# Expert rows moved by pairs: one indirect gather for two items, one indirect store for each

## The chip, the cores and the metric

The kernel runs on one core of a Trainium2 chip. The metric is the device time of one launch in microseconds; 1227.3 us is the median of three runs of the kernel before (1226.41 to 1228.67).

## What is computed

One encoder layer on 512 tokens of width 1024, all in float32. A mixer (one wide input projection, a short gated convolution, a 31-tap convolution, chunked spatial gating, three sigmoid gates, an output projection) is added to x, and a mixture of experts follows, in which each token picks one of 4 groups and then 2 of the group's 8 experts. A last RMSNorm ends it. The part that matters here, cut from the reference:

```
top_logit, top_idx = lax.top_k(exp_logits, TOP_K)            # TOP_K = 2
expert = (g_idx[:, None] * EXPERTS_PER_GROUP + top_idx).reshape(-1)
xb = h_pad[slot_tok].reshape(n_blocks, MOE_BLOCK, d)         # the rows of each expert
yb = (silu(xe @ w1[e]) * (xe @ w3[e])) @ w2[e]               # for every block
y = segment_sum(yb * slot_w[:, None], slot_tok, ...)[:t]
```

So there are 512 x 2 = 1024 rows of 1024 numbers (4 KB) that go through an expert, and 32 experts whose weights (4 MB for w1 and w3, 2 MB for w2) are each read once.

## The kernel before

The five engines run programs written by hand, and semaphores alone order them. The first half of the kernel is the mixer, on TensorE with each operand split in a high and a low part. It is not touched. Then:

**Routing** (L1216 to L1318, on VectorE, in order; `step` waits for each result before the next). From the logits it finds each token's two experts, counts tokens per expert with two small products, and cuts each expert's tokens into *items* of 64 slots (`SLOTS`), 36 items with these inputs, filled from slot 0 up. An item belongs to one expert; two items make a pair. `is_item` (52 columns, `RUN`, one for each item) and `is_q` (64 columns, one for each slot) mark where every token lands, and a product of them on TensorE (L504) gives the list of rows, 64 slots by 52 items: a token number in a filled slot, plus 512 for a second choice. From it come `row_x` (what to gather; an empty slot is cut down to the last token, so that it gathers something) and `row_y` (where to store; an empty slot has a row of its own behind the real ones). Then VectorE makes the table `tab` (L1298 to L1311): number of pairs, and for each item its weight buffer and turn. `tab_ready` is set after it, and TensorE, ScalarE, POOL and SyncE read their loop counts from the table.

**Gather.** POOL copies an item's column of `row_x` (L887) and issues an indirect DMA (L880) of 64 rows from the normalised tokens in DRAM into half of the tile `xg`. Two such gathers fill `xg` for a pair. TensorE waits for `tab_ready`, then for the gather, and turns `xg` round by eight transposes (L518); VectorE scales them into `xgT`.

**Loop over items** (TensorE). `up` (L524): 8 steps of k, for each two products into the two halves of a bank. ScalarE and VectorE make the activation, TensorE turns it round (L569), `down` (L533) multiplies by w2, ScalarE copies the result to `ey` (L771): slots in partitions 0 to 63 hold the first half of each row, 64 to 127 the second. After the `up` of a pair's second item TensorE transposes the rows of the next pair.

**Store.** POOL waits for `ey`, copies the item's rows of `row_y` (L913) and issues two indirect DMAs (L904), each of up to 64 half rows. Where an item has at most 32 tokens (`less`, six VectorE steps from L1333), stores, and gathers from the third pair on, move 32 rows in place of 64. The rows in DRAM (`ys`) are read back at the end (L324), weighted and added.

**Weights.** SyncE streams them through three buffers. It loads a buffer again when TensorE has got through the item that ends the expert in it: the first half of w13 after half of `up` (`m13_half`, L305), the second half after all of it, w2 after `down`. Three experts are loaded ahead of the loop.

Of the kernel before, what the change touches and what calls it, by code (L numbers as in the profile page):

```python
# [19 lines left out]
F32 = mybir.dt.float32  # L20
F32R = mybir.dt.float32r
I32 = mybir.dt.int32
U32 = mybir.dt.uint32
# [17 lines left out]
RUN = ITEMS + 4  # L41
RING = 3
# [24 lines left out]
def build(nc, xT, stream, params, wsT, bs, wr, rbias, gfin, w13, w2, consts, out):  # L67
    with ExitStack() as ctx:
# [6 lines left out]
        def at(name, shape, dt, offset):  # L75
            return nc.alloc_sbuf_tensor_at(name, shape, dt, offset=base + offset)
# [101 lines left out]
        filled = small_tile("filled", [P, RUN])  # L178
        past = small_tile("past", [P, RUN])
        row_y = small_tile("row_y", [P, RUN, 2], U32)  # L180
        row_x = small_tile("row_x", [P, RUN], U32)
        reach = small_tile("reach", [P, E])
        lessf = small_tile("lessf", [P, RUN])
        less = small_tile("less", [P, RUN], I32)
        item_rows = [small_tile(f"item_rows{s}", [SLOTS, 2], U32) for s in range(2)]
        next_rows = [small_tile(f"next_rows{s}", [SLOTS, 1], U32) for s in range(2)]
# [6 lines left out]
        is_q = at("is_q", [P, 2 * TT, SLOTS], F32, R9)  # L193
        is_item = at("is_item", [P, 2 * TT, RUN], F32, R9 + 4 * KB)
# [14 lines left out]
        ys = nc.dram_tensor("ys", [2 * T + RUN * SLOTS, D], F32, kind="Internal").ap()  # L209
# [3 lines left out]
        def bank(name, shape):  # L213
# [22 lines left out]
            value_scaled""".split()  # L236
# [95 lines left out]
        def _(pe):  # L332
# [170 lines left out]
            for a in range(2 * TT):  # L503
                last = nc.tensor.matmul(st[1][0:SLOTS, 0:RUN], is_q[:, a, :], is_item[:, a, :],  # L504
                                        start=(a == 0), stop=(a == 2 * TT - 1))
            last.then_inc(S["rows_ps"], 1)
# [45 lines left out]
            pe.wait_ge(S["xg_ld"], 32)  # L552
            rows_T()
            with pe.Fori(0, pairs) as i:
                for s in range(2):
                    n = 2 * i + s
                    turn = pe.value_load(tab[0:1, ds(n + T_TURN, 1)], min_val=16, max_val=16 * TURNS)
                    turn13 = pe.snap(turn * 2)
                    buf = pe.value_load(tab[0:1, ds(n + T_BUF, 1)], min_val=0, max_val=RING - 1)

                    pe.wait_ge(S["xgT_ready"], i + 1)
                    by_buffer(buf, turn13, w13_ld, up, s)
                    if s == 1:

                        pe.wait_ge(S["xg_ld"], i * 32 + 64)
# [10 lines left out]
        def _(act):  # L576
# [198 lines left out]
            with act.Fori(1, pairs) as i:  # L775
                for s in range(2):
                    item(s, 2 * i + s, 32 * i)
# [9 lines left out]
        def _(pool):  # L787
# [88 lines left out]
            def half_empty(n):  # L876
                return pool.value_load(less[0:1, ds(n, 1)], min_val=0, max_val=1) == 1

            def fetch_rows(s, rows):
                nc.gpsimd.indirect_dma_start(  # L880
                    xg[s * SLOTS:s * SLOTS + rows, :], None, hs[:, :],
                    bass.IndirectOffsetOnAxis(ap=next_rows[s][0:rows, :], axis=0),
                    bounds_check=T - 1).then_inc(S["xg_ld"], 16)

            def rows_of(n, s):

                nc.gpsimd.tensor_copy(next_rows[s][:, :], row_x[0:SLOTS, ds(n, 1)]).then_inc(S["x_rows"], 1)  # L887
                pool.wait_ge(S["x_rows"], n + 1)
                pool.sem_inc(S["x_fetch"], 1)

            def fetch_pair(i):

                short = [half_empty(2 * i + s) for s in range(2)]
                pool.wait_ge(S["xgT_ps"], i)
                for s in range(2):
                    rows_of(2 * i + s, s)
                    with pool.If(short[s]):
                        fetch_rows(s, SLOTS // 2)
                    with pool.Else():
                        fetch_rows(s, SLOTS)  # L900

            def store_rows(s, rows):
                for j in range(2):
                    nc.gpsimd.indirect_dma_start(  # L904
                        ys_halves, bass.IndirectOffsetOnAxis(ap=item_rows[s][0:rows, j:j + 1], axis=0),
                        ey[s][j * SLOTS:j * SLOTS + rows, :], None,
                        bounds_check=2 * (2 * T + RUN * SLOTS) - 1).then_inc(y_st[s], 16)

            def store(n, s):

                short = half_empty(n)
                pool.wait_ge(S["y_copied"], n + 1)
                nc.gpsimd.tensor_copy(item_rows[s][:, :], row_y[0:SLOTS, ds(n, 1), :].rearrange("p a j -> p (a j)"))\  # L913
                    .then_inc(S["y_rows"], 1)
                pool.wait_ge(S["y_rows"], n + 1)
                pool.sem_inc(S["y_store"], 1)
                with pool.If(short):
                    store_rows(s, SLOTS // 2)
                with pool.Else():
                    store_rows(s, SLOTS)  # L920

            pool.wait_ge(S["rows_stored"], 16 * TT)
# [4 lines left out]
            for n in range(4):  # L927
                if n == 2:
                    pool.wait_ge(S["xgT_ps"], 1)
                rows_of(n, n % 2)  # L930
                fetch_rows(n % 2, SLOTS)
            pool.wait_ge(S["rows_ready"], 2)
            pool.wait_ge(S["tab_ready"], 1)
            pairs = pool.value_load(tab[0:1, T_N:T_N + 1], min_val=PAIRS_MIN, max_val=ITEMS // 2)
            with pool.Fori(0, pairs) as i:
                store(2 * i, 0)
                fetch_pair(i + 2)
                store(2 * i + 1, 1)
            stored = pool.snap(pairs * 32)
            loaded = pool.snap(pairs * 32 + 64)  # L940
# [11 lines left out]
        def _(dve):  # L952
# [273 lines left out]
            V.memset(lessf[:, ITEMS:], 1.0).then_inc(S["preset_done"], 1)  # L1226
            dve.wait_ge(S["preset_done"], 5)
# [32 lines left out]
            for shift in (1, 2, 4, 8, 16):  # L1260
# [9 lines left out]
            marks = scr[:, 0:8 * (RUN - 1)].rearrange("p (a i) -> p a i", a=8)  # L1270
            pos8, item8, q8, value8 = (a[:, :, :].rearrange("p k t -> p (k t)") for a in (posf, pitem, pq, value))
            step(STT(marks, over(cst[:, C_ITEM + 1:C_ITEM + RUN], [P, 8, RUN - 1], 1), float(SLOTS),
                     over(pos8, [P, 8, RUN - 1], 2), ALU.mult, ALU.is_le))
            step(V.tensor_reduce(item8, marks, AX.X, ALU.add))
            step(STT(q8, item8, -float(SLOTS), pos8, ALU.mult, ALU.add))

            step(TTo(value8, cst[:, C_TOK:C_TOK + 8], pos8, ALU.subtract))
            step(TTo(is_item[:, :, :], over(cst[:, C_ITEM:C_ITEM + RUN], [P, 8, RUN], 1), over(item8, [P, 8, RUN], 2),
                     ALU.is_equal))
            step(TTo(is_item[:, :, :], is_item[:, :, :], over(value8, [P, 8, RUN], 2), ALU.mult))  # L1280
            step(TTo(is_q[:, :, :], over(cst[:, C_Q:C_Q + SLOTS], [P, 8, SLOTS], 1), over(q8, [P, 8, SLOTS], 2),
# [6 lines left out]
            part = slice(0, SLOTS)  # L1288
            step(TTo(filled[part, :], st[1][part, 0:RUN], cst[part, C_SLOT:C_SLOT + RUN], ALU.add))

            step(TS(past[part, :], filled[part, :], float(T), -float(T), ALU.is_ge, ALU.mult))
            step(TTo(past[part, :], past[part, :], filled[part, :], ALU.add))
            step(TS(row_x[part, :], past[part, :], float(T - 1), None, ALU.min))
            dve.sem_inc(S["rows_ready"], 1)

            for j in range(2):
                step(TS(row_y[part, :, j], filled[part, :], 2.0, float(j), ALU.mult, ALU.add))
# [35 lines left out]
            step(STT(reach[:, :], istart, float(SLOTS), count, ALU.mult, ALU.add))  # L1333
            step(TS(reach[:, :], reach[:, :], -float(SLOTS // 2), None, ALU.add))
            step(STT(owner, over(cst[:, C_ITEM:C_ITEM + ITEMS], [P, ITEMS, E], 2), float(SLOTS),
                     over(reach[:, :], [P, ITEMS, E], 1), ALU.mult, ALU.is_ge))
            step(V.tensor_reduce(lessf[:, 0:ITEMS], owner, AX.X, ALU.add))
            step(TTo(lessf[:, 0:ITEMS], lessf[:, 0:ITEMS], itemf[:, :], ALU.subtract))
            step(V.tensor_copy(less[:, :], lessf[:, :]))
            dve.sem_inc(S["rows_ready"], 1)  # L1340
# [101 lines left out]
```

## Time and profile before

| | |
|---|---|
| median of three runs | 1227.3 us |
| the profiled execution | 1224.88 us |
| its span, first to last instruction | 1223.1 us |
| PE, DVE, ACT, POOL busy | 1093.1, 457.6, 286.8, 462.0 us |
| mean granted TensorE clock | 0.956 |
| moved by DMA | 289.2 MB |

PE is TensorE's products and PEld its weight loads, DVE is VectorE, ACT ScalarE, POOL GpSimd, SP SyncE; a trailing q marks an engine's queue of instructions that aren't counted as busy. A tile's name stands as out<-in. Times in the trace are in microseconds from the span's start.

### The profile page before, as it was taken

The page shows a single profiled execution, that of the slowest core. Times are in us where ns is not written, and L with a number is a line of the kernel's source. Part 1 is how long each engine was busy: PE and PEld are TensorE (multiplying, and loading weights), DVE is VectorE, ACT ScalarE, POOL GpSimd, SP SyncE. Part 2 cuts the span into 40 slices and gives each one's busy share as a digit, 9 for nine tenths or more (in the row PEclk, how much of TensorE's full clock was granted, in tenths as well). Part 3 has the DMA queues.
Part 4 walks back from the last instruction along what each step waited for, and adds up shares of the span by engine and source line. Part 5 has one row for each costly group of instructions (what it writes and reads, how often), then busy time and mean ns, then how long its engine had stood idle before and what let it go on. Part 6 is the DMA issues. An engine that isn't in the chain of part 4 may idle for free.

```text
span 1223.1 us, 14611 instructions
## 1 busy us (share of the span) xinstructions
PE 1093.1 (89%) x4844; PEld 683.3 (56%) x4845; DVE 457.6 (37%) x705; ACT 286.8 (23%) x362; POOL 462.0 (38%) x460
## 2 busy tenths in 40 slices
PE   7999999999999999999996488888888888888780
PEld 4888888888788888888874233333332333333220
DVE  5999997644465055411214600011000100010005
ACT  5322332223454244322323001011101110010002
POOL 4544566556783455444430222222222222222120
PEclk8999999999999999999998699999999999999895
DMA  6222222222232232232297499999999999999975
GB/s 222 77 96 104 103 103 83 89 103 103 88 118 70 103 143 97 103 106 76 102 392 284 155 389 409 394 401 400 408 391 389 402 409 409 405 412 413 408 283 213
DMA packets 31752, 289.20 MB, mean 236 GB/s; under 512 B 4704, under 2 KB 4848, under 8 KB 12400
## 3 DMA queue, kind: packets, MB, share of 16 engines
q1 hardware_dynamic: 25856, 271.03, 56.5%
q0 software_dynamic: 5872, 17.85, 4.0%
q8 instruction: 14, 0.23, 0.1%
q14 instruction: 10, 0.08, 0.0%
HBM read 278.25 MB, written 10.62 MB: 236 GB/s over the span
## 4 chain that ended last, share of the span: by engine, by line
PE 79%; DVE 6%; DMA 5%; issue 4%; POOL 3%; ACT 3%; SPq 0%; POOLq 0%; DVEq 0%; ACTq 0%
PE mm L524 19%; PE mm L339 15%; PE mm L338 15%; PE mm L340 14%; PE mm L533 11%; DMA ew<-in_w 3%; POOL w_lo L794 2%; PE st L569 1%; DVE eup L1346 1%; DVE eact L1348 1%; ACT esig L764 1%; ACT eactT L766 1%; POOL sqv_sum L836 1%; DMA xt<-in_xT 1%; PE st L456 1%
## 5 line engine op out<-in xcount | busy, mean ns | idle before, releaser
L794 POOL TENSOR_TENSOR w_lo<-w_raw,w_hi 128x512 fp32r<-128x512 f32 x216 | 281.7, 1336 | 241.6 <-ACT w_hi L584 241.6
L524 PE MATMUL mm<-ew,xgT 128*64 128x512 f32 x1152 | 258.9, 602 | 5.7 <-DMA ew<-in_w 3.9
L338 PE MATMUL mm<-h_hi,w_hi 128*128 128x512 f32 x576 | 225.4, 391 | 0.0
L339 PE MATMUL mm<-h_lo,w_hi 128*128 128x512 f32 x576 | 224.3, 389 | 0.0
L340 PE MATMUL mm<-h_hi,w_lo 128*128 128x512 f32 x576 | 224.3, 389 | 0.0
L524 PEld LDWEIGHTS mm<-ew,xgT 128*64 128x64 f32 x1152 | 86.0, 139 | 172.4 <-issue 166.4
L1346 DVE TENSOR_TENSOR eup<-mm,esig 128x256 f32<-128x256 f32 x36 | 15.3, 425 | 440.2 <-ACT esig L764 440.2
L533 PE MATMUL mm<-ew,eactT 128*64 128x512 f32 x576 | 149.4, 666 | 28.6 <-ACT eactT L766 28.6
L1035 DVE SCALAR_TENSOR_TENSOR tr<-zb_pad,par,tr 128x512 f32<-128x512 f32 x232 | 154.8, 746 | 0.0
L584 ACT ACTIVATE w_hi<-w_raw 128x2048 fp32r<-128x2048 f32 x54 | 103.2, 1912 | 115.6 <-PE mm L340 109.2
L338 PEld LDWEIGHTS mm<-h_hi,w_hi 128*128 128x128 f32 x576 | 108.1, 188 | 23.4 <-issue 0.7
L339 PEld LDWEIGHTS mm<-h_lo,w_hi 128*128 128x128 f32 x576 | 108.1, 188 | 23.2 <-issue 0.7
L340 PEld LDWEIGHTS mm<-h_hi,w_lo 128*128 128x128 f32 x576 | 108.1, 188 | 22.7
L533 PEld LDWEIGHTS mm<-ew,eactT 128*64 128x64 f32 x576 | 43.8, 152 | 111.1 <-issue 111.1
L913 POOL COPY item_rows<-row_y 64x2 uint32 x36 | 6.5, 181 | 227.3 <-ACT ey L771 227.3
L904 POOL DMA_INDIRECT ys<-ey,item_rows x72 | 65.2, 906 | 46.8 <-issue 25.8
L764 ACT ACTIVATE esig<-mm 128x256 f32<-128x256 f32 x36 | 13.8, 384 | 254.4 <-PE mm L524 254.4
L771 ACT ACTIVATE ey<-mm 128x512 f32<-128x512 f32 x36 | 21.5, 597 | 166.5 <-PE mm L533 166.5
L880 POOL DMA_INDIRECT xg<-hs,next_rows x40 | 39.4, 985 | 39.4 <-POOL next_rows L887 25.6
L569 PE MATMUL st<-cst,eact 128*128 128x128 f32 x72 | 15.8, 301 | 31.9 <-DVE eact L1348 31.9
L1161 DVE TENSOR_TENSOR sig<-mm,sig 128x512 f32<-128x512 f32 x16 | 11.1, 692 | 87.0 <-PE mm L340 87.0
L887 POOL COPY next_rows<-row_x 64x1 uint32 (+1 forms) x40 | 8.9, 223 | 90.0 <-PE tr L518 82.6
(261 smaller groups left out, 1186.5 us busy)
## 6 DMA issues: line engine op xcount, KB each, us to landing
ew<-in_w SPq DMA_DIRECT2D x96, 2048.0 KB, 24.9
w_raw<-in_stream SPq DMA_DIRECT2D x54, 1024.0 KB, 4.8
got<-ys SPq DMA_DIRECT2D x8, 512.0 KB, 6.8
w_raw<-in_stream SPq DMA_DIRECT2D x4, 512.0 KB, 8.8
xt<-in_xT SPq DMA_DIRECT2D x4, 512.0 KB, 8.6
x1T<-in_xT POOLq DMA_DIRECT2D x1, 2048.0 KB, 10.4
hs<-h SPq DMA_DIRECT2D x4, 512.0 KB, 5.4
out_dram<-x_tok SPq DMA_DIRECT2D x4, 512.0 KB, 2.6
```

The lines of the kernel that those rows point to most:

```text
L338: nc.tensor.matmul(acc[:, :], w_hi[s][:, j, k, :], hi[:, k, :], start=(k == 0), stop=False)
L339: nc.tensor.matmul(acc[:, :], w_hi[s][:, j, k, :], lo[:, k, :], start=False, stop=False)
L340: last = nc.tensor.matmul(acc[:, :], w_lo[s][:, j, k, :], hi[:, k, :], start=False, stop=(k == K - 1))
L524: last = nc.tensor.matmul(mm[s][0][j * SLOTS:(j + 1) * SLOTS, :], xgT[:, k, s * SLOTS:(s + 1) * SLOTS], ew13[w][:, k, j, :], start=(k == 0 ...
L533: last = nc.tensor.matmul(mm[s][1][j * SLOTS:(j + 1) * SLOTS, :], eactT[s][:, c % 2, (c // 2) * SLOTS:(c // 2 + 1) * SLOTS], ew2[w][:, c, ...
L569: last = nc.tensor.transpose(st[s][:, c * P:(c + 1) * P], eact[s][:, c * P:(c + 1) * P], ident)
L584: A(w_hi[s][:, :, :, :], w_raw[s][:, :, :, :], ACT.Copy).then_inc(S["w_hi_ready"], 1)
L794: last = TTo(w_lo[s][:, :, at_k, :], w_raw[s][:, :, at_k, :], w_hi[s][:, :, at_k, :].bitcast(F32), ALU.subtract)
L880: nc.gpsimd.indirect_dma_start(xg[s * SLOTS:s * SLOTS + rows, :], None, hs[:, :], bass.IndirectOffsetOnAxis(ap=next_rows[s][0:rows, :], ax ...
L904: nc.gpsimd.indirect_dma_start(ys_halves, bass.IndirectOffsetOnAxis(ap=item_rows[s][0:rows, j:j + 1], axis=0), ey[s][j * SLOTS:j * SLOTS + ...
L1035: STT(conv_acc[s], z, w, conv_acc[s], ALU.mult, ALU.add).then_inc(S["tap_done"], 1)
L1346: TTo(eup[s][:, :], mm[s][0][:, 0:FF // 2], esig[s][:, :], ALU.mult).then_inc(S["eup_ready"], 1)
```

## The change

A pair's rows are gathered by one indirect DMA of 128 rows, and an item's result is stored by one of 128 half rows. Empty slots now carry an index beyond the bounds check, and the DMA is told to pass over those; `ys` keeps only the 1024 real rows, and `xg` is cleared once. The half-empty cases (`less`, the branches on POOL) go.

The lists are made by pairs: `is_q` has 128 columns, `is_item` 26 (`RUNS`), and the product on TensorE has 128 slots by 26 pairs. A second group of products makes the list for the stores, in which partition j x 64 + q stands for half j of slot q. The first two gathers take their rows straight from `row_x`.

```
             for a in range(2 * TT):
-                last = nc.tensor.matmul(st[1][0:SLOTS, 0:RUN], is_q[:, a, :], is_item[:, a, :],
+                last = nc.tensor.matmul(st[1][:, 0:RUNS], is_q[:, a, :], is_item[:, a, :],
                                         start=(a == 0), stop=(a == 2 * TT - 1))
+            last.then_inc(S["rows_ps"], 1)
+            for s in range(2):
+                at_s = slice(s * SLOTS, (s + 1) * SLOTS)
+                for a in range(2 * TT):
+                    for j in range(2):
+                        last = nc.tensor.matmul(mm[1][1][j * SLOTS:(j + 1) * SLOTS, s * RUNS:(s + 1) * RUNS],
+                                                is_q[:, a, at_s], is_item[:, a, :],
+                                                start=(a == 0), stop=(a == 2 * TT - 1))
             last.then_inc(S["rows_ps"], 1)
...
-            pe.wait_ge(S["xg_ld"], 32)
+            pe.wait_ge(S["xg_ld"], 16)
...
+            def fetch_rows(rows):
                 nc.gpsimd.indirect_dma_start(
-                    xg[s * SLOTS:s * SLOTS + rows, :], None, hs[:, :],
-                    bass.IndirectOffsetOnAxis(ap=next_rows[s][0:rows, :], axis=0),
-                    bounds_check=T - 1).then_inc(S["xg_ld"], 16)
+                    xg[:, :], None, hs[:, :], bass.IndirectOffsetOnAxis(ap=rows, axis=0),
+                    bounds_check=T - 1, oob_is_err=False).then_inc(S["xg_ld"], 16)
...
+                nc.gpsimd.tensor_copy(item_rows[s][:, :], row_y[:, s, ds(i, 1)]).then_inc(S["y_rows"], 1)
                 pool.wait_ge(S["y_rows"], n + 1)
                 pool.sem_inc(S["y_store"], 1)
-                with pool.If(short):
-                    store_rows(s, SLOTS // 2)
-                with pool.Else():
-                    store_rows(s, SLOTS)
+                nc.gpsimd.indirect_dma_start(
+                    ys_halves, bass.IndirectOffsetOnAxis(ap=item_rows[s][:, :], axis=0), ey[s][:, :], None,
+                    bounds_check=4 * T - 1, oob_is_err=False).then_inc(y_st[s], 16)
...
-            V.memset(lessf[:, ITEMS:], 1.0).then_inc(S["preset_done"], 1)
-            dve.wait_ge(S["preset_done"], 5)
+            for part, s in ((slice(0, SLOTS), 0), (slice(SLOTS, P), 1)):
+                TS(to_128[:, part], cst[:, C_Q:C_Q + SLOTS], float(s * SLOTS), None, ALU.add).then_inc(S["preset_done"], 1)
+                slots = cst[part, C_SLOT:C_SLOT + RUN].rearrange("p (i s) -> p s i", s=2)
+                V.tensor_copy(slot_of[part, :], slots[:, s, :]).then_inc(S["preset_done"], 1)
+                TS(half_of[part, :, :], slots, 2.0, float(s), ALU.mult, ALU.add).then_inc(S["preset_done"], 1)
+            dve.wait_ge(S["preset_done"], 10)
...
-            step(TTo(is_q[:, :, :], over(cst[:, C_Q:C_Q + SLOTS], [P, 8, SLOTS], 1), over(q8, [P, 8, SLOTS], 2),
+            step(TTo(is_q[:, :, :], over(to_128[:, :], [P, 8, P], 1), over(q8, [P, 8, P], 2),
                      ALU.is_equal))
...
-            step(TS(row_x[part, :], past[part, :], float(T - 1), None, ALU.min))
+            step(TTo(row_x[:, :], past[:, :], filled[:, :], ALU.add))
             dve.sem_inc(S["rows_ready"], 1)
 
-            for j in range(2):
-                step(TS(row_y[part, :, j], filled[part, :], 2.0, float(j), ALU.mult, ALU.add))
+            dve.wait_ge(S["rows_ps"], 2)
+            step(STT(row_y[:, :, :].rearrange("p s i -> p (s i)"), mm[1][1][:, 0:2 * RUNS], 2.0,
+                     half_of[:, :, :].rearrange("p s i -> p (s i)"), ALU.mult, ALU.add))
             step(V.tensor_reduce(itemf[:, :], owner, AX.X, ALU.add))
```

## Rows read from the trace of the kernel before

**Rows 1.** The page's 40 slices of the span: busy tenths of TensorE and the DMA engines.
```profile
PE   7999999999999999999996488888888888888780
...
DMA  6222222222232232232297499999999999999975
```
**Rows 2.** Chain of waits, start of the expert stage: start us, us, what.
```profile
677.54 1.96 PE st L504 x16
...
681.74 1.04 POOL xg L880
...
683.85 3.66 DMA xg<-hs,next_rows
...
687.55 1.98 PE tr L518 x8
...
691.38 9.51 PE mm L524 x32
```
**Rows 3.** Timeline, routing: start, us, engine, line, op, out<-in, shapes, count, idle before.
```profile
660.85 0.06 DVE L1226 MEMSET lessf<- 128x4 f32 x1
...
661.53 0.18 DVE L1230 RECIPROCAL small<-small 128x4 f32<-128x4 f32 x1 [0.62 <-ACT small L741]
...
673.85 0.58 DVE L1272 SCALAR_TENSOR_TENSOR scr<-cst,posf 128x408 f32<-128x408 f32 x1
...
676.73 0.69 DVE L1281 TENSOR_TENSOR is_q<-cst,pq 128x512 f32<-128x512 f32 x1
677.54 1.78 PEld L504 LDWEIGHTS st<-is_item,is_q 128*64 128x64 f32 x16 [7.30 <-DVEq L1283]
...
679.60 0.20 DVE L1289 TENSOR_TENSOR filled<-st,cst 64x52 f32<-64x52 f32 x1 [0.27 <-PE st L504]
...
680.29 0.18 DVE L1293 TENSOR_SCALAR row_x<-past 64x52 uint32<-64x52 f32 x1
...
681.08 1.75 DVE L1298 TENSOR_REDUCE itemf<-scr 128x48 f32<-128x1536 f32 x1
...
685.87 0.19 DVE L1311 TENSOR_SCALAR tab<-buff 128x48 int32<-128x48 f32 x1
...
687.55 1.57 PEld L518 LDWEIGHTS tr<-cst,xg 128*128 128x128 f32 x8 [8.23 <-DMA xg<-hs,next_rows]
```
**Rows 4.** Stretches of 5 us: length, engines' busy us (count), granted clock, DMA share, GB/s.
```profile
680.00:685.00 5.00, 0.00 (x0) 0.00 (x0) 4.54 (x11) 0.00 (x0) 2.43 (x4) 0.50 0.18 52
...
690.00:695.00 5.00, 3.62 (x10) 1.19 (x12) 4.86 (x7) 0.00 (x0) 3.45 (x3) 0.50 0.20 56
```
**Rows 5.** DMA view, 698 to 1137 us; last line: issues in the whole run.
```profile
q1 hardware_dynamic: 11279, 164.35, 93.2%
q0 software_dynamic: 4303, 11.54, 7.3%
...
ys<-ey,item_rows POOLq DMA_INDIRECT x64, 6.9
xg<-hs,next_rows POOLq DMA_INDIRECT x32, 9.1
...
ys<-ey,item_rows POOLq DMA_INDIRECT x72, 6.7
```
**Rows 6.** Who waited for whom, expert stage: total us, times, longest.
```profile
SPq L305 <- PE mm L524: 123.4, 29, 17.0
...
POOL item_rows L913 <- ACT ey L771: 214.1, 34, 12.8
```
**Rows 7.** Chain of waits, end of the expert stage.
```profile
1131.00 6.88 PE mm L524 x32
1137.90 41.26 DMA ew<-in_w
...
1194.65 0.37 POOL ys L904
...
1195.87 2.26 DMA ys<-ey,item_rows
```
**Rows 8.** TensorE's timeline after 1140 us; last line: L524's group in the page.
```profile
1147.69 10.02 PE L524 MATMUL mm<-ew,xgT 128*64 128x512 f32 x32 [3.50 <-DMA ew<-in_w]
...
1179.20 7.09 PE L524 MATMUL mm<-ew,xgT 128*64 128x512 f32 x32 [0.36 <-DMA ew<-in_w]
...
L524 PE MATMUL mm<-ew,xgT 128*64 128x512 f32 x1152 | 258.9, 602 | 5.7 <-DMA ew<-in_w 3.9
```

More of the change, by code:

```diff
@@ L41 @@
 RUN = ITEMS + 4
+RUNS = RUN // 2
 RING = 3
@@ L177, in build @@
         value = small_tile("value", [P, 2, TT])
[L178 to L186, printed above, removed]
+        filled = small_tile("filled", [P, RUNS])
+        past = small_tile("past", [P, RUNS])
+        row_y = small_tile("row_y", [P, 2, RUNS], U32)
+        row_x = small_tile("row_x", [P, RUNS], U32)
+        item_rows = [small_tile(f"item_rows{s}", [P, 1], U32) for s in range(2)]
+        next_rows = small_tile("next_rows", [P, 1], U32)
+        to_128 = small_tile("to_128", [P, P])
+        slot_of = small_tile("slot_of", [P, RUNS])
+        half_of = small_tile("half_of", [P, 2, RUNS])
         itemf = small_tile("itemf", [P, ITEMS])
@@ L192, in build @@
         tab = small_tile("tab", [P, E + 2 + 2 * ITEMS], I32)
-        is_q = at("is_q", [P, 2 * TT, SLOTS], F32, R9)
-        is_item = at("is_item", [P, 2 * TT, RUN], F32, R9 + 4 * KB)
+        is_q = at("is_q", [P, 2 * TT, P], F32, R9)
+        is_item = at("is_item", [P, 2 * TT, RUNS], F32, R9 + 4 * KB)
         T_END, T_N, T_TURN, T_BUF = 0, E, E + 2, E + 2 + ITEMS
@@ L207, in build @@
         hs = nc.dram_tensor("hs", [T, D], F32, kind="Internal").ap()
-        ys = nc.dram_tensor("ys", [2 * T + RUN * SLOTS, D], F32, kind="Internal").ap()
+        ys = nc.dram_tensor("ys", [2 * T, D], F32, kind="Internal").ap()
         ys_halves = ys.rearrange("r (j f) -> (r j) f", j=2)
@@ L235, in build @@
             rows_ready x_rows y_rows x_fetch y_store w_hi_half hp_hi_ready hp_lo_ready gate_scaled
-            value_scaled""".split()
+            value_scaled xg_clear""".split()
         S = {n: sem(n) for n in names}
@@ L563, in _ @@
                     if s == 1:
-                        pe.wait_ge(S["xg_ld"], i * 32 + 64)
+                        pe.wait_ge(S["xg_ld"], i * 16 + 32)
                         rows_T()
@@ L776, in _ @@
                 for s in range(2):
-                    item(s, 2 * i + s, 32 * i)
+                    item(s, 2 * i + s, 16 * i)
             for t in range(TT):
@@ L873, in _ @@
                     split(2 * i + (PGC + 2 + s), s)
-            def half_empty(n):
-                return pool.value_load(less[0:1, ds(n, 1)], min_val=0, max_val=1) == 1
-            def fetch_rows(s, rows):
+            def fetch_rows(rows):
                 nc.gpsimd.indirect_dma_start(
-                    xg[s * SLOTS:s * SLOTS + rows, :], None, hs[:, :],
-                    bass.IndirectOffsetOnAxis(ap=next_rows[s][0:rows, :], axis=0),
-                    bounds_check=T - 1).then_inc(S["xg_ld"], 16)
@@ L885, in rows_of @@
-            def rows_of(n, s):
-                nc.gpsimd.tensor_copy(next_rows[s][:, :], row_x[0:SLOTS, ds(n, 1)]).then_inc(S["x_rows"], 1)
-                pool.wait_ge(S["x_rows"], n + 1)
-                pool.sem_inc(S["x_fetch"], 1)
[L891 to L898, printed above, removed]
-                    with pool.Else():
-                        fetch_rows(s, SLOTS)
@@ L902, in store_rows @@
-            def store_rows(s, rows):
-                for j in range(2):
[L904 to L911, printed above, removed]
+                    xg[:, :], None, hs[:, :], bass.IndirectOffsetOnAxis(ap=rows, axis=0),
@@ L912, in store, with fetch_pair @@
+                    bounds_check=T - 1, oob_is_err=False).then_inc(S["xg_ld"], 16)
+            def fetch_pair(i):
+                pool.wait_ge(S["xgT_ps"], i)
+                nc.gpsimd.tensor_copy(next_rows[:, :], row_x[:, ds(i, 1)]).then_inc(S["x_rows"], 1)
+                pool.wait_ge(S["x_rows"], i - 1)
+                pool.sem_inc(S["x_fetch"], 1)
+                fetch_rows(next_rows[:, :])
+            def store(i, s):
+                n = 2 * i + s
                 pool.wait_ge(S["y_copied"], n + 1)
-                nc.gpsimd.tensor_copy(item_rows[s][:, :], row_y[0:SLOTS, ds(n, 1), :].rearrange("p a j -> p (a j)"))\
-                    .then_inc(S["y_rows"], 1)
+                nc.gpsimd.tensor_copy(item_rows[s][:, :], row_y[:, s, ds(i, 1)]).then_inc(S["y_rows"], 1)
@@ L915, in store @@
                 pool.wait_ge(S["y_rows"], n + 1)
                 pool.sem_inc(S["y_store"], 1)
-                with pool.If(short):
-                    store_rows(s, SLOTS // 2)
-                with pool.Else():
-                    store_rows(s, SLOTS)
+                nc.gpsimd.indirect_dma_start(
+                    ys_halves, bass.IndirectOffsetOnAxis(ap=item_rows[s][:, :], axis=0), ey[s][:, :], None,
+                    bounds_check=4 * T - 1, oob_is_err=False).then_inc(y_st[s], 16)
@@ L922, in _ @@
+            nc.gpsimd.memset(xg[:, :], 0.0).then_inc(S["xg_clear"], 1)
+            pool.wait_ge(S["xg_clear"], 1)
             pool.wait_ge(S["rows_stored"], 16 * TT)
@@ L924, in _ @@
             pool.wait_ge(S["rows_ready"], 1)
[L927 to L932, printed above, removed]
+            fetch_rows(row_x[:, 0:1])
+            pool.wait_ge(S["xgT_ps"], 1)
+            fetch_rows(row_x[:, 1:2])
             pool.wait_ge(S["tab_ready"], 1)
@@ L935, in _ @@
             with pool.Fori(0, pairs) as i:
-                store(2 * i, 0)
+                store(i, 0)
                 fetch_pair(i + 2)
-                store(2 * i + 1, 1)
-            stored = pool.snap(pairs * 32)
-            loaded = pool.snap(pairs * 32 + 64)
+                store(i, 1)
+            stored = pool.snap(pairs * 16)
+            loaded = pool.snap(pairs * 16 + 32)
             for s in range(2):
@@ L1268, in _ @@
             step(V.tensor_reduce(posf[:, :, :], ehots[:, :, :, :], AX.X, ALU.add))
-            marks = scr[:, 0:8 * (RUN - 1)].rearrange("p (a i) -> p a i", a=8)
+            marks = scr[:, 0:8 * (RUNS - 1)].rearrange("p (a i) -> p a i", a=8)
             pos8, item8, q8, value8 = (a[:, :, :].rearrange("p k t -> p (k t)") for a in (posf, pitem, pq, value))
-            step(STT(marks, over(cst[:, C_ITEM + 1:C_ITEM + RUN], [P, 8, RUN - 1], 1), float(SLOTS),
-                     over(pos8, [P, 8, RUN - 1], 2), ALU.mult, ALU.is_le))
+            step(STT(marks, over(cst[:, C_ITEM + 1:C_ITEM + RUNS], [P, 8, RUNS - 1], 1), float(P),
+                     over(pos8, [P, 8, RUNS - 1], 2), ALU.mult, ALU.is_le))
             step(V.tensor_reduce(item8, marks, AX.X, ALU.add))
-            step(STT(q8, item8, -float(SLOTS), pos8, ALU.mult, ALU.add))
+            step(STT(q8, item8, -float(P), pos8, ALU.mult, ALU.add))
             step(TTo(value8, cst[:, C_TOK:C_TOK + 8], pos8, ALU.subtract))
-            step(TTo(is_item[:, :, :], over(cst[:, C_ITEM:C_ITEM + RUN], [P, 8, RUN], 1), over(item8, [P, 8, RUN], 2),
+            step(TTo(is_item[:, :, :], over(cst[:, C_ITEM:C_ITEM + RUNS], [P, 8, RUNS], 1), over(item8, [P, 8, RUNS], 2),
                      ALU.is_equal))
-            step(TTo(is_item[:, :, :], is_item[:, :, :], over(value8, [P, 8, RUN], 2), ALU.mult))
-            step(TTo(is_q[:, :, :], over(cst[:, C_Q:C_Q + SLOTS], [P, 8, SLOTS], 1), over(q8, [P, 8, SLOTS], 2),
+            step(TTo(is_item[:, :, :], is_item[:, :, :], over(value8, [P, 8, RUNS], 2), ALU.mult))
+            step(TTo(is_q[:, :, :], over(to_128[:, :], [P, 8, P], 1), over(q8, [P, 8, P], 2),
                      ALU.is_equal))
@@ L1287, in _ @@
             dve.wait_ge(S["rows_ps"], 1)
[L1288 to L1292, printed above, removed]
-            step(TS(row_x[part, :], past[part, :], float(T - 1), None, ALU.min))
+            step(TTo(filled[:, :], st[1][:, 0:RUNS], slot_of[:, :], ALU.add))
+            step(TS(past[:, :], filled[:, :], float(T), -float(T), ALU.is_ge, ALU.mult))
+            step(TTo(row_x[:, :], past[:, :], filled[:, :], ALU.add))
             dve.sem_inc(S["rows_ready"], 1)
-            for j in range(2):
-                step(TS(row_y[part, :, j], filled[part, :], 2.0, float(j), ALU.mult, ALU.add))
+            dve.wait_ge(S["rows_ps"], 2)
+            step(STT(row_y[:, :, :].rearrange("p s i -> p (s i)"), mm[1][1][:, 0:2 * RUNS], 2.0,
+                     half_of[:, :, :].rearrange("p s i -> p (s i)"), ALU.mult, ALU.add))
             step(V.tensor_reduce(itemf[:, :], owner, AX.X, ALU.add))
@@ L1330, in _ @@
             rows(0)
[L1333 to L1340, printed above, removed]
             pairs = dve.value_load(tab[0:1, T_N:T_N + 1], min_val=PAIRS_MIN, max_val=ITEMS // 2)
```

## Prediction

> **What bounds the kernel now.** I read the page's slices first: up to about half of the span TensorE is at 9 with the DMA engines near 2, and from slice 24 to slice 38 TensorE is at 8 or 9 and the DMA engines at 9 [rows 1]. So the expert stage, which the change touches, has two full resources, and I had to find which of them ends last. I then read the chain of waits at the start of that stage [rows 2]: list products on TensorE (677.54), first gather issued (681.74), second gather landed (687.51), transposes, then the first expert products at 691.38. With the routing's timeline beside it [rows 3], the gather is seen to be late by little: the table of items is complete at 685.87 + 0.19 = 686.06, and TensorE waits for that too before its transposes. Third, the DMA view of 698 to 1137: hardware queue 93.2%, software queue 7.3% of 16 engines, so full [rows 5]. Fourth, who waits: SyncE's weight loads wait for TensorE to free a ring buffer (29 times in each of its three waits, of which one is shown), and POOL waits 214.1 us for results to store [rows 6]. Fifth, the chain at the end [rows 7] and TensorE's own timeline there [rows 8]: TensorE's first-layer products waited 3.9 us for weights in the whole run; 3.50 of it comes at 1144 and 0.36 at the last expert's weights, and the end follows them. So TensorE's chain and the weight traffic finish within about 4 us of each other. Two things follow. Whatever delays the first product delays both, since weights cannot be refilled before products free a buffer. And a lighter DMA load gives back only what TensorE waits: 3.50 + 0.36, and the 10.02 us that the pass after the wait took where the last took 7.09 (2.93 more): 6.8 us at most.
>
> **Start of the expert stage: the larger term.** Both groups of list products now stand ahead of the table, because VectorE takes its steps in order: it makes the gather's list, waits for the second group, makes the store's list, and only then begins the table with L1298. Before, there were 8 products, each two records: 16 weight loads of 128x64 in 1.78 us, 0.111 us each, and the last product ended 0.17 us after the loads [rows 2, 3]. With 26 columns to stream in place of 52 the loads are the longer part. The new first group has 16 loads of 128x128; the nearest row is the transposes' 8 such loads in 1.57 us [rows 3], 0.196 each, so 3.1 us. The second has 2 x 8 x 2 products, 64 loads of 128x64: 64 x 0.111 = 7.1 us. The granted clock there was 0.50, the 1.2 GHz level, from 680 to 685 as well as in the first products' stretch from 690 to 695 [rows 4], and I take the level to stay.
> The lists begin where they did: VectorE's four passes over 408 or 416 elements (0.58 us, first row L1272) become 200 or 208 and save some 0.2 each by the slope to the 512-element L1281 (0.69), and that last doubles and costs 0.5: -0.3. Six more presets stand ahead of the reciprocal at 661.53; five small memsets ended at 660.91, so 0.6 us of cover hides most of them; at 0.2 each (a 52-column operation is 0.18 to 0.20) they would cost 0.6, and I take +0.3. Zero together, with 0.5 either way.
> Second list ready: 677.54 + 3.1 + 7.1 + 0.17 = 687.9. Row list for the stores 0.3 us; then from L1298 to the end of the table 4.98 us as before (681.08 to 686.06) [rows 3]: 693.2, against 686.06. TensorE then reads the number of pairs into a register. The trace only bounds that: it was done when the gather landed, 1.45 us after the table, so between 0 and 1.45; I take 0.7, the middle. Transposes at 693.9 in place of 687.55: **+6.4 us**.
> The Trainium skill, DMA: Bandwidth & Descriptors, Latency and other measured facts, gives about 600 ns as the floor of such a register load; by it the transposes come at 693.8 and this term is +6.3. No row here has that load by itself.
> Bounds: if the two halves of the second group run side by side it costs 3.55 us, and the term is +2.8; if the whole pack runs at the 2.4 GHz level, +1.3; with 0.246 and 0.122 us a record (transposes 1.98/8, old products 1.96/16) and the whole 1.45, +8.7.
> The new gather itself needs no copy and is one of 128 rows. Its list is ready at 680.8 + 0.7 = 681.5, POOL starts about 1.1 us later, and even with twice the old issue (1.04) it lands by 682.6 + 1.0 + 3.7 = 687.3, 6.6 us before the table: hidden, and hidden too is what the gather saves. Without that cover it would be worth no more than the 1.5 us by which it was late before.
>
> **In the loop: POOL.** An item loses one indirect issue, half a copy and a pair's second gather; the six steps that sized the short items go from VectorE behind the first transposes. POOL waits 214.1 us for results [rows 6], so I cost this at nothing, and a 128-row issue of up to twice 1.04 us as well. Nothing waits behind it but later stores.
>
> **In the loop: DMA.** From 698 to 1137, 11.54 MB went through the software queue in 7.3% of 439 us, 32.0 us of all engines, for 64 stores and 32 gathers [rows 5]: at 4 KB a row 1409 rows each way, 44 an item. Real rows are 512 x 2 = 1024 by the reference, over 36 items (72 stores in the whole run, two an item [rows 5]): 28.4. If empty slots move nothing and the rest is even over the engines, 35% of 32.0 us goes, 11.3, or 12.4 over the 481 us to the last weights. That is over the cap, so the cap of 6.8 would be the gain. But slots are filled from 0 up, and empty ones lie at the same places in every list: an engine that serves the first places keeps its load, and each weight load needs all engines. From none to 6.8, I take **-2.0**, nearer to none for that reason.
> The Trainium skill, same page, The descriptor swizzle, gives an engine of a 128-partition transfer four neighbouring partitions out of each 32 of one half. If that holds for lists, the engine of the first places would carry four rows for two items in a gather and four half rows in a store, exactly the even share of 32-row moves: no gain in the loop, sum +5.2. No run here shows it; it lies inside my own range.
>
> **Tail.** The last item's store was two issues, at 1194.65 and 1195.87, and landed 2.26 us after the second [rows 7]. With one, 1.2 us goes; if 128 entries take a microsecond longer to issue, 0.2. I take **-1.2**.
>
> **Sum.** +6.4 - 2.0 - 1.2 = +3.2 us. On the profiled execution (1224.9 us, of which the span is 1223.1) that is 1228.1; it ran 2.4 us under the median of 1227.3, so I forecast 1230.5. The bound for a measurable change is 0.2%, 2.5 us.
>
> **Rivals.**
> Faster: empty rows move nothing, the rest is even, and the second group's halves run side by side. +2.8 - 6.8 - 1.2 = -5.2, 1222.1. For it: records of L524 come in such pairs, 32 of them in 6.88 us. Against: weight loads, not streams, bound these products, and those came one behind another in L504. It decides where the table is done before 691.
> No change: even rows, list at full price: +6.4 - 6.8 - 1.2 = -1.6, 1225.7. For it, the full DMA share; against, the fixed places.
> Much slower: places matter more than I think (an engine serves eight neighbouring places: 8 rows for two items in gathers, 4 an item, and 8 half rows, 4, in stores, against an even 2.75), or empty slots move data all the same (64 rows an item against 44). Both add some 45% of 32.0 us, 14.5, or 15.9 over 481: +6.4 + 15.9 - 1.2 = +21.1, 1248.4, and less where lists are shorter than eight. For it: weight traffic already ends last by 3.9 us, so all of it counts. Against: a slot out of bounds has no row to move, and the trace has no such move. If empty slots move data, the change does not do what it says.
>
> **How the numbers follow.** Forecast 0.45 (own range 1227.5 to 1233.5; 0.31 slower, 0.14 within the bound), faster rival 0.22 (0.18 faster, 0.04 within), no change 0.13 (0.04, 0.08 within, 0.01 slower), much slower 0.20. Together faster 0.22, same 0.26, slower 0.52. The range reaches down to the faster rival and up to most of the slow one, 1222 to 1245.
>
> **What would show it.** Right: 64 short records ahead of the row list of the stores, the table done near 693, the first product near 697.7, and one store between the last result and the final loads. The loop term is read from TensorE's waits for weights after 1140 and from the software queue's megabytes: near 7.5 MB in the same stretch if empty slots move nothing, above 11.5 if they do. Bytes that fall while the wait for weights grows speak for crowded engines. Wrong: a first product at or before 694, or waits for weights from early in the loop.

## The result

The changed kernel takes 1218.77 us, median of four runs (1217.16 to 1219.24), against 1227.0 before in the same comparison: a ratio of 0.9928, interval 0.9911 to 0.9946. It is 8.2 us faster. The forecast was 1230.5, slower. The profiled execution took 1219.24 (span 1217.4), 5.6 under that of before; it is the highest of its four runs, and that of before lay under all of its own, so steps read from the two profiles add up to 5.6, and 2.6 us lie between executions.

The profile after, chain of waits at the start of the expert stage (start, us, what), to set beside [rows 2, 3]:

```profile
677.07 3.62 PE st L505 x16
680.68 3.58 PE mm L512 x64
...
689.32 0.20 DVE tab L1302
...
689.57 1.20 issue
...
694.41 9.29 PE mm L533 x32
```

Both groups of list products (L505 for the gathers, L512 for the stores) stand in the chain, as forecast, but the 64 records of the second took 3.58 us and not 7.1. The table is done at 689.5 (686.06 before), the first product starts at 694.41 (691.38): 3.0 us later.

The DMA view of the same stretch as in [rows 5], 698 to 1137:

```profile
q1 hardware_dynamic: 11694, 170.45, 92.2%
q0 software_dynamic: 4704, 7.60, 4.6%
```

The columns are packets, MB, and the time that the packets took as a share of 16 engines. The software queue (gathers and stores) moved 7.60 MB in place of 11.54, as the real rows make it. The line above it is the one to look at. The hardware queue, which in this stretch carries the weights, moved more, 170.45 MB, in less of the engines' time. The price of a MB is the share times 439 us, divided by the MB: 2.49 us of all engines before, 2.375 after. The weights themselves became 4.6% cheaper, and no step of mine had that. Their loads landed after 16.1 us in the median of the whole run, 24.9 before. TensorE's last pass through `up`, and the group of `up` in the page [rows 8]:

```profile
1174.79 7.04 PE L533 MATMUL mm<-ew,xgT 128*64 128x512 f32 x32
...
L533 PE MATMUL mm<-ew,xgT 128*64 128x512 f32 x1152 | 255.7, 597 | 1.7 <-DVE xgT L1317 1.7
```

No wait for weights is left. From the start of the first product to the end of the last item's first layer it is 494.9 us before (691.38 to 1186.29) and 487.4 after (694.41 to 1181.83): 7.5 us less. From the end of the last products to the end of the span (1192.62 to 1223.1, then 1188.15 to 1217.4) it is 1.2 us less, one store in place of two. So +3.0 - 7.5 - 1.2 = -5.7 us. By the medians the loop gave more: if the start and the end cost the same in every execution, 8.2 + 3.0 - 1.2 = 10.0 us.

### The profile page after: what moved, and what is told of

The parts are those of the page before. It is cut to its first block, busy times and chain, and to the rows that moved or that the text cites. A ratio compares the mean times of both kernels' runs of the same rounds, so it can differ in the third digit from the quotient of the medians.

```text
span 1217.4 us, 14173 instructions
## 1 busy us (share of the span) xinstructions
PE 1093.9 (90%) x4908; PEld 688.4 (57%) x4909; DVE 453.6 (37%) x702; ACT 286.7 (24%) x362; POOL 409.9 (34%) x382
## 4 chain that ended last, share of the span: by engine, by line
PE 82%; DVE 6%; issue 4%; POOL 3%; ACT 3%; DMA 1%; SPq 0%; POOLq 0%; DVEq 0%; ACTq 0%
PE mm L533 21%; PE mm L340 15%; PE mm L339 15%; PE mm L341 15%; PE mm L542 12%; POOL w_lo L803 2%; PE st L578 1%; DVE eact L1331 1%; DVE eup L1329 1%; ACT eactT L775 1%; ACT esig L773 1%; POOL sqv_sum L845 1%; DMA xt<-in_xT 1%; PE st L457 1%; DVE x_tok L1340 1%
## 5 line engine op out<-in xcount | busy, mean ns | idle before, releaser
L533 PE MATMUL mm<-ew,xgT 128*64 128x512 f32 x1152 | 255.7, 597 | 1.7 <-DVE xgT L1317 1.7
L904 POOL COPY item_rows<-row_y 128x1 uint32 x36 | 6.5, 180 | 289.6 <-ACT ey L780 289.6
L907 POOL DMA_INDIRECT ys<-ey,item_rows x36 | 36.2, 1004 | 31.2 <-POOL item_rows L904 31.2
L578 PEld LDWEIGHTS st<-cst,eact 128*128 128x128 f32 x72 | 7.2, 141 | 51.9 <-DVE eact L1331 51.9
L895 POOL COPY next_rows<-row_x 128x1 uint32 x18 | 3.3, 183 | 92.9 <-PE tr L527 92.9
## 6 DMA issues: line engine op xcount, KB each, us to landing
ew<-in_w SPq DMA_DIRECT2D x96, 2048.0 KB, 16.1
```

The lines of the kernel that those rows point to most:

```text
L533: last = nc.tensor.matmul(mm[s][0][j * SLOTS:(j + 1) * SLOTS, :], xgT[:, k, s * SLOTS:(s + 1) * SLOTS], ew13[w][:, k, j, :], start=(k == 0 ...
L907: nc.gpsimd.indirect_dma_start(ys_halves, bass.IndirectOffsetOnAxis(ap=item_rows[s][:, :], axis=0), ey[s][:, :], None, bounds_check=4 * T ...
```

## The experiments

Ratios are to the kernel before, in the same runs; each time is a median. The price of the weights is worked out as above, from 698 to 1137, in the one profiled execution of each kernel.

**Do the empty slots' reads of one row make the loop slow?** The first theory: before the change all empty slots read the last token's row, and 16 engines crowd on it. Its rival: the amount that moves. In the kernel before:

```
-            step(TS(row_x[part, :], past[part, :], float(T - 1), None, ALU.min))
+            step(TS(reach_x[part, :], past[part, :], float(T), cst[part, C_SLOT:C_SLOT + 1], ALU.is_ge, ALU.mult))
+            step(TS(reach_x[part, :], reach_x[part, :], float(2 * T - 448), 0.0, ALU.subtract, ALU.max))
+            step(STT(past[part, :], past[part, :], float(T), past[part, :], ALU.is_lt, ALU.mult))
+            step(TTo(row_x[part, :], past[part, :], reach_x[part, :], ALU.add))
```

> The kernel before, but its empty slots gather 64 different rows (448 to 511 by slot) in place of the last token's row for all; as many rows and bytes move as before. Three more VectorE steps stand ahead of the table (about 0.65 us). Theory one (the loop was slow because all empty slots read one and the same row of DRAM): TensorE's waits for weights after 1140 (3.86 us) and the slow pass behind them go, 11.5 MB still go through the software queue, time 1220 to 1223. Theory two (it is the amount that was moved): the waits stay, time 1227 to 1228.5.

1228.44 us, ratio 1.0008 (0.9994 to 1.0022); weights 2.50 us a MB. Nothing gained: the one row is not the cause.

In the changed kernel, empty slots of the gathers cut down to the last token's row again:

```
-            step(TTo(row_x[:, :], past[:, :], filled[:, :], ALU.add))
+            step(TTo(past[:, :], past[:, :], filled[:, :], ALU.add))
+            step(TS(row_x[:, :], past[:, :], float(T - 1), None, ALU.min))
```

> The changed kernel, but empty slots of a gather are cut down to the last token's row again, so that every gather moves 128 rows; stores still pass over empty slots. Gathers of 20 pairs move 2560 rows, of which 1536 are empty slots, and the stores 1024: 3584 rows in all, near what the kernel before moved, but nearly twice as many reads of the one row. Theory one (one row): weights late as before or worse, 1227 to 1240. Theory two (amount): about as late as before, 1226 to 1230.

1218.96 us, ratio 0.9939 (0.9918 to 0.9960); weights 2.37 us a MB. Its DMA view, 698 to 1137:

```profile
q1 hardware_dynamic: 11604, 169.15, 91.2%
q0 software_dynamic: 4737, 11.93, 6.9%
```

More bytes went through the software queue than before the change (11.93 against 11.54 MB), in the time of the changed kernel. Both theories missed, and neither can carry the gain by itself: with 128-row gathers the amount cost no time either. The run with 128 different rows for the empty slots says the same:

```
-            step(TTo(row_x[:, :], past[:, :], filled[:, :], ALU.add))
+            step(TTo(past[:, :], past[:, :], filled[:, :], ALU.add))
+            step(TS(spread[:, :], past[:, :], float(T), slot_of[:, 0:1], ALU.is_ge, ALU.mult))
+            step(TS(spread[:, :], spread[:, :], float(2 * T - 384), 0.0, ALU.subtract, ALU.max))
...
```

> The changed kernel, but empty slots of a gather fetch 128 different rows (384 to 511 by place): the same rows and bytes as in the run with one row, without the one row. Three more VectorE steps ahead of the table than that run. Theory one (one row): TensorE waits little or not at all for weights, 1218.5 to 1222. Theory two (amount): as the run with one row plus 0.6 us, 1226 to 1230.

1218.87 us, ratio 0.9926 (0.9898 to 0.9954). What is left of the change is the form of the transfers: how many partitions of the on-chip memory (SBUF) a list covers, and how many lists there are.

**Which transfer, and which of the two?** In the changed kernel, two gathers of 64 rows in place of one of 128, from the third pair on; the index tiles for them are made behind the first transposes:

```
+                for s in range(2):
+                    nc.gpsimd.indirect_dma_start(
+                        xg[s * SLOTS:(s + 1) * SLOTS, :], None, hs[:, :],
+                        bass.IndirectOffsetOnAxis(ap=next_rows[:, s:s + 1], axis=0),
+                        bounds_check=T - 1, oob_is_err=False).then_inc(S["xg_ld"], 16)
```

> The changed kernel, but from the third pair on a pair is gathered by two indirect DMAs of 64 rows into partitions 0 to 63 and 64 to 127, as before; empty slots are still passed over, so the bytes stay (7.5 MB through the software queue in 698 to 1137). Theory one (a DMA over 64 or 32 partitions makes the weight packets beside it slow, a DMA over 128 doesn't): weights get later, landing in a median above 18 us, TensorE waits for them again, time 1220.5 to 1225. Theory two (it was the 32-row moves, or the stores alone): 1218.8 to 1219.5.

1223.89 us, ratio 0.9967 (0.9952 to 0.9982); weights 2.475 us a MB. DMA view and TensorE's timeline:

```profile
q1 hardware_dynamic: 11307, 164.81, 92.9%
q0 software_dynamic: 4899, 7.45, 5.1%
...
1151.80 8.74 PE L536 MATMUL mm<-ew,xgT 128*64 128x512 f32 x32 [2.67 <-DMA ew<-in_w]
```

As few bytes as after, and the high price of the weights is back, with waits for them as before [rows 8]: 2.67 us here and 1.84 at 1181.86. (This profiled execution took 1226.8 us, the longest of the run's ten, so its waits are large for it.) The counterpart has as many gathers and bytes, but each over all 128 partitions:

```
+                for s in range(2):
+                    nc.gpsimd.indirect_dma_start(
+                        xg[:, s * FF:(s + 1) * FF], None, hs.rearrange("r (j f) -> (r j) f", j=2),
+                        bass.IndirectOffsetOnAxis(ap=next_rows[:, s:s + 1], axis=0),
+                        bounds_check=2 * T - 1, oob_is_err=False).then_inc(S["xg_ld"], 16)
```

> The changed kernel, but from the third pair on a pair is gathered by two indirect DMAs over all 128 partitions, each of one half of the columns: as many gathers and bytes as with two DMAs of 64 rows. Theory one (partitions of a DMA): no wait for weights, 1218.5 to 1219.5. Rival (the number of indirect DMAs makes the weights late): as late as with two DMAs of 64 rows, 1220.5 to 1225.

1217.80 us, ratio 0.9930 (0.9907 to 0.9952); weights 2.37 us a MB:

```profile
q1 hardware_dynamic: 11712, 170.74, 92.3%
```

The software queue moved 7.63 MB. So it is not the number of gathers but their 64 partitions: 6.1 us between these two kernels. They differ also in the size of a piece, 4 KB rows against 2 KB half rows; but the changed kernel gathers 4 KB rows into 128 partitions at 2.375, so that is not it.

The price is paid beside the gathers. Stretches of 2 us, columns as in [rows 4] (the last two are the DMA share and GB/s), with 64-row gathers issued at 831.30 and 832.57:

```profile
836.00:838.00 2.00, 2.00 (x12) 0.65 (x10) 0.00 (x0) 0.00 (x0) 1.12 (x2) 1.00 0.91 342
840.00:842.00 2.00, 2.00 (x10) 0.46 (x6) 0.00 (x0) 0.00 (x0) 0.00 (x0) 1.00 0.96 287
846.00:848.00 2.00, 2.00 (x8) 0.76 (x6) 0.00 (x0) 0.00 (x0) 0.00 (x0) 0.51 1.03 440
```

And by columns, issued at 828.62 and 829.96:

```profile
834.00:836.00 2.00, 2.00 (x12) 0.74 (x10) 0.00 (x0) 0.00 (x0) 1.04 (x1) 1.00 1.05 436
836.00:838.00 2.00, 2.00 (x12) 0.76 (x10) 0.00 (x0) 0.00 (x0) 0.00 (x0) 1.00 0.98 405
838.00:840.00 2.00, 1.31 (x8) 0.15 (x2) 0.23 (x1) 0.38 (x1) 0.00 (x0) 1.00 1.02 418
```

The engines are busy throughout, but behind 64-row gathers they move less. The same holds for all 13 pairs gathered from 740 to 1100, in stretches of 2 us with a share of 0.9 or more: the 8 us that begin 2 us behind a pair's last gather issue carried 346 GB/s in the mean in the kernel before and 360 with 64-row gathers, but 423 in the changed kernel and 413 by columns. The other stretches carried 424 to 429 in all four.

Stores in the old form:

```
+                for j in range(2):
+                    nc.gpsimd.indirect_dma_start(
+                        ys_halves, bass.IndirectOffsetOnAxis(ap=item_rows[s][:, j:j + 1], axis=0),
+                        ey[s][j * SLOTS:(j + 1) * SLOTS, :], None,
+                        bounds_check=4 * T - 1, oob_is_err=False).then_inc(y_st[s], 16)
```

> The changed kernel, but an item is stored by two indirect DMAs of 64 half rows, from partitions 0 to 63 and from 64 to 127, as before; empty slots are passed over. The last store costs about 1.2 us more at the end. Theory one (partitions of a DMA, stores too): weights later, waits for them, 1221 to 1226. Theory two (only gathers, or only 32-row moves): 1220 to 1220.5, all of it at the end.

1221.08 us, ratio 0.9947 (0.9927 to 0.9967); weights 2.37 us a MB, no wait for them. Of the 2.3 us over the changed kernel, the second store at the end is 1.0 in the two profiles (30.2 us from the last products to the end, against 29.2); the rest lies inside the intervals of the two ratios. A store's 64 partitions don't touch the price of the weights. Both together:

> The changed kernel with both of these: two gathers of 64 rows a pair and two stores of 64 half rows an item, empty slots passed over. Theory one (partitions of a DMA): waits for weights as in the kernel before or nearly, that is 1225 to 1230 with the first product 3 us later than before and less to move. Theory two (only 32-row moves slow the weights): 1220 to 1221.

1224.41 us, ratio 0.9987 (0.9972 to 1.0002); weights 2.475 us a MB. TensorE waits three times, 0.42, 1.46 and 0.18 us. This kernel has the slow weights of before but only 7.60 MB in the software queue. It is 2.7 us faster than the kernel before by the medians, 1.6 by the ratio, although its lists cost the 3.0 us at the start; so its loop is some 5 us shorter (489.6 against 494.9 in the profiles, 487.4 after). The gathers' 64 partitions are thus about 5 of the loop's 10 us (1223.89 against 1218.77 and 1217.80). What the other half is stays open: beside slow weights the amount may count, which it did not beside fast ones, or it is the 32-row moves, which no experiment has by themselves.

**Why the second list was cheap.**

```
-                for a in range(2 * TT):
-                    for j in range(2):
+                for j in range(2):
+                    for a in range(2 * TT):
```

> The changed kernel, but the second group of list products goes through all of one half of the bank before the other half, in place of the two halves by turns. Theory one (weight loads into the two halves run side by side, which halved the group's 7.1 us): the group takes 7.0 us in place of 3.6, the first expert product comes 3.5 us later, time 1222 to 1223. Theory two (a narrow product is just cheaper than the row that I took): the group stays at 3.6 us and the time at 1218.8.

1221.36 us, ratio 0.9946 (0.9929 to 0.9963). Chain of waits:

```profile
678.12 3.62 PE st L505 x16
681.73 5.77 PE mm L512 x64
...
697.66 9.67 PE mm L533 x32
```

5.77 us in place of 3.58 with only the order changed. The first product comes 3.3 us later, 1.1 of which this execution was late ahead of the lists. Both ran at a granted clock of 0.50, the 1.2 GHz level; the stretch of this run, columns as in [rows 4]:

```profile
680.00:685.00 5.00, 5.00 (x48) 4.94 (x48) 0.55 (x3) 0.00 (x0) 1.07 (x1) 0.50 0.00 0
```

By turns, a load into one half costs less than behind another into the same half; that is 2.2 of the 3.5 us that I had too much. The two theories each had a part of it. The other 1.3 are in the price itself: 0.090 us a record in one half, against 0.111 in the row that I took [rows 3]. That row streamed 52 columns in place of 26; that this makes the difference is not tested.

**Do the places matter?** Slots dealt out or packed over the places of an item, by a permuted table of constants:

```
+    order = order.reshape(2, 4, 8).transpose(0, 2, 1).reshape(-1)     # dealt out
+    order = order.reshape(8, 2, 4).transpose(1, 0, 2).reshape(-1)     # eight together
+    consts[:, C_Q:C_Q + SLOTS] = order
```

> The changed kernel, but the 64 slots of an item lie at other places: slots 0 to 7 at places 0, 4, 8 up to 28 and so on, so that neighbouring slots fall to eight different groups of four places. If an engine serves four neighbouring places of each 32 (as the descriptor swizzle has it for a direct transfer), the rows are nearly even over the engines: weights land a little earlier than in the changed kernel (median 16.1 us), time unchanged, 1217 to 1220. If places don't matter, landing within 1 us of 16.1.

> The changed kernel, but slots 0 to 7 lie at places 0 to 3 and 32 to 35, slots 8 to 15 at 4 to 7 and 36 to 39, and so on: the places that one engine serves in the descriptor swizzle of a direct transfer. If gathers and stores of a list are dealt to the engines in that way, one engine of each eight gets over twice the mean load (estimate: 268 rows of 4 KB against a mean of 128), weights land later than in the changed kernel (median 16.1 us) and TensorE waits for some: 1220 to 1232. If places don't matter in that way, or each engine takes eight neighbouring places: 1218 to 1219.5 and landing at or below 16.1.

Dealt out: 1220.33 in the one run, weights landing after 14.9 us in the median. Eight together: 1218.14, ratio 0.9935 (0.9913 to 0.9957), landing after 17.1, where 1220 to 1232 was expected if one engine got twice the load. Neither time differs clearly from the changed kernel's. The landings differ by a microsecond each way from the 16.1 of the changed kernel, in the order that was expected; but each is one execution, and kernels with unmoved places also landed from 15.4 (64-partition stores) to 18.2 (empty slots reading one row). TensorE waits for no weights here, so a small difference could not show in the time; how a list is dealt to the engines stays open.

**Taking the 3 us back.** VectorE makes the table before it waits for the second list:

```
             dve.sem_inc(S["tab_ready"], 1)
+
+            dve.wait_ge(S["rows_ps"], 2)
+            step(STT(row_y[:, :, :].rearrange("p s i -> p (s i)"), mm[1][1][:, 0:2 * RUNS], 2.0,
...
+            dve.sem_inc(S["rows_ready"], 1)
```

> The changed kernel, but VectorE makes the table right after the gather's list and waits for the second group of list products only after it; POOL waits for the stores' list before its loop. The table is done near 686.4 in place of 689.5, the first expert product near 691.4 in place of 694.4, and the 3 us are kept to the end, since TensorE bounds the loop: 1215.5 to 1216.5. Rival (weights become late when everything starts earlier, or the gather does): 1217 to 1219.

1216.74 us, ratio 0.9913 (0.9891 to 0.9934), 2.0 under the changed kernel; the two intervals overlap, so the time alone doesn't show the gain. In this profile everything ran a microsecond later up to the lists (678.21 against 677.07); from there the table took 9.5 us (687.7) where it had taken 12.4. And the first transposes ahead of the table's wait, on TensorE and on VectorE:

> As the run with the table first, and TensorE turns the first pair's rows before it waits for the table, and VectorE scales them before the stores' list and the weights of the two choices. The first expert product near 689.5 to 690, limited by the first gather's landing: 1213.5 to 1215. Rival (the start is no longer what the end hangs on): as with the table first alone.

1214.54 us, ratio 0.9903 (0.9878 to 0.9927). Chain:

```profile
682.37 3.27 DMA xg<-hs,row_x
...
689.53 9.09 PE mm L531 x32
```

The gather is now what the first product waits for, at 689.53 against 694.41, and every run of this version (up to 1216.01) is faster than every run of the changed kernel (from 1217.16).

## Why the prediction was wrong

**What held.** The first product came later, the tail gave 1.2 as computed, and POOL stayed off the chain until the end (a 128-row gather issued in 1.00 to 1.07 us, 64 rows in 0.98). That a late start delays the weights as well could not show: after the change TensorE waits for none.

**The start, +6.4 forecast, +3.0 measured.** The step that failed is the second list's 7.1 us, from the loads of the one old group. It was 3.50 us of loads: going by turns between two halves took off 2.2, and a record in one half cost 0.090 and not 0.111. I had nearly that size (3.55) as a bound and gave it to a rival, against which I argued that loads came one behind another in L504. Those all went into one half, so the row could not speak for two. The other sizes were off by less: the first group 3.49 us of loads for 3.1; TensorE's register read 1.2 us for 0.7; the lists began 0.5 earlier, not level, which is less than executions differ by (677.07 to 678.21 in four kernels of this form).
The Trainium skill, DMA: Bandwidth & Descriptors, Latency and other measured facts, has about 600 ns as the floor of a register load; 1.2 us passed here between the end of the table and the transposes, with the semaphore and the instructions around the load in it.

**The loop, -2.0 forecast, -7.5 measured.** This step put the wrong sign on the whole: with it right the sum is -2.3, with only the first right -0.2. I priced the software queue's own share of the engines, 32.0 us, and asked how much of it goes. The larger part was elsewhere: gathers over 64 partitions raised the price of the weight packets beside them, in the mean from 2.375 to 2.49 us a MB. Over the 87 loads of 2048 KB for the 29 experts that are loaded in the loop (182 MB) that is some 21 us of the engines' time, more than the 11.3 that I computed for the empty rows. I had taken the weights' price as fixed, the 164.35 MB in 93.2% of 439 us [rows 5] as what they cost, and held it against no stretch without gathers. The trace of before had such stretches: 427 GB/s away from the gathers, 346 behind them.
My cap of 6.8 was near, and TensorE's waits went altogether. The further 0.7 us is less than executions differ by: in the ten kernels in which TensorE waits for no weights the same stretch took 485.6 to 488.7 us. By the medians, 10.0, the cap was too low; it was read from an execution 2.1 us under the median. The granted clock was 0.96 from 740 to 1100 in both kernels.

**The faster rival** (1222.1) came nearest, +2.8 - 6.8 - 1.2, in part by luck. Its first term halved the old price for halves side by side; measured were a lower price and a saving of 38% by turns, which together come to about half. Its second term had the wrong cause: the empty rows moved nothing, but the run in which they moved again was as fast. **The slow rival** fell with it: with all 128 rows moving the time didn't rise, and packed places didn't raise it either.

What is shown is that gathers over 64 partitions in place of 128 raise the price of the weights beside them, and that this is about 5 us of the time. Why they do is not shown: the Trainium skill, DMA: Bandwidth & Descriptors, The descriptor swizzle, says that in a transfer of 128 partitions each engine writes one port of SBUF. If lists go by it too, weights and 128-row gathers would keep the engines apart, and a 64-row one may not; the runs show the prices, no port. That stores don't do it would fit, since they read SBUF and don't write it. Whether the 32-row moves of the kernel before were worse than 64 was not tried.

## What to carry to other kernels

Where a small transfer runs beside a stream that fills the DMA engines, compare the stream's time per byte with and without it: the small one may cost more in the stream's packets than in its own. Give a gather into SBUF all 128 partitions, by rows or by columns, before cutting its bytes. And before a new list is put ahead of a table that all engines wait for, ask which of them needs the list: here the first store came 25 us after it (684.5, and ScalarE's first result after 709.7).

## What was not expected of the hardware

With gathers over 64 partitions the weights cost 2.475 to 2.50 us of all 16 engines a MB in four kernels, with gathers over 128 partitions 2.37 to 2.375 in ten, one of them with stores from 64 partitions. The difference lies in the few microseconds behind a gather: the busy engines moved 332 to 360 GB/s there in the four, against 413 to 424 in five of the ten, and 424 to 429 elsewhere in all nine. TensorE's weight loads of 128x64 at a granted clock of 0.50, the 1.2 GHz level, came every 0.055 us when they went into two halves of the output by turns, and every 0.090 when they went into one half.
